# A decoder layer on eight cores: first chunk through the residual buffers, angles one chunk early, more second buffers

### Which function is being tuned?

```python
u = rmsnorm(x, g1); proj = u @ w_in            # conv gates, q, k/v for three branches, branch gates
y_conv = bg * conv3(cg * xin)                  # depthwise, 512 channels
q, k = rope(q), rope(k)                        # sines and cosines of positions
# attention, 8 heads of 64, 2 key groups: compressed (blocks of 32, stride 16) + selected
# (16 blocks of 64, chosen by the compressed branch's weights) + window of 512
y_att = g_c * o_cmp + g_s * o_slc + g_w * o_win
h1 = x  + rmsnorm(concat(rmsnorm(y_conv), rmsnorm(y_att)) @ w_out, p1)
h2 = h1 + rmsnorm(cross_attention(rmsnorm(h1), mem) , p2)   # 4 heads of 256
out = h2 + rmsnorm((silu(g) * up) @ w_down, p3)             # hidden width 2816
```

### What does the change do?

Twelve things, none of which alters what the layer computes. (1) Chunk 0 is read into H alone and normalised from there; TensorE transposes it, and the constants come behind it. (2) Mask, block and second-stage constants are loaded later; the four compressed masks become one, moved by a shifted identity. (3) The angles of chunk c+1 are made inside the selected branch of chunk c, at 0.15 of it (RT has its own room now); the sines stand behind the value projection, with 32 more columns for the compressed keys' positions. (4) The query columns are laid out so that a roped half goes to QS in one DMA instead of four. (5) NA is 4. (6) The convolution's half of the mixed rows (MTC), and gpost, have two buffers. (7) The last residual add writes FO, which is stored; H is refilled without waiting for the store. (8) At half time of the down product VectorE copies the banks first and ScalarE squares the copy. (9) The softmax denominators take one VectorE operation fewer in two branches. (10) The gate's 1 is added once. (11) Positions are loaded earlier. (12) The DMA scratch is set to 8192.

```diff
-NA, NB = 3, 5
+NA, NB = 4, 5
@@ attention_stages
-    add(0.2, "angles", c)
+    if c == 0:
+        add(0.2, "angles", 0)
     for blk in ("kc", "vc"):
         add(8 * MM_US, "proj", c, blk)
     for tt in range(4):
         add(1.1, "vg", c, tt)
+    add(0.0, "sines", c)
...
     if c + 1 < n:
+        ahead.append((0.15, (0.0, ("angles", c + 1))))
@@ tensor_program
-            pe.wait_ge(*ev.at("cast_consts"))
+            pe.wait_ge(*ev.at("cast_shift"))
             for stage, *a in order:
-                if stage == "turn" and a[0] != "a":
+                if stage == "turn" and (a[0] != "a" or a[1] == 0):
                     pe_turn(*a)
@@ act_unit
-            if kind == "a":
+            if kind == "a" and c == 0:
+                act.wait_ge(*ev.at("h", 0, tt))
+                src, n = H[:, tt, :], D
+            elif kind == "a":
@@ act_half
-                act.wait_ge(*ev.at("mm", "down", c, 0, 21, tt // 2))
-                act_square(B.of("down", c, 0, tt)[:, :], 512, 36 + 2 * tt, "fin", c, tt, 0)
+                act.wait_ge(*ev.at("bank_read", "down", c, 0, tt))
+                act_square(ACC[:, tt, :], 512, 36 + 2 * tt, "fin", c, tt, 0)
@@ sp_rope
             for x in range(2):
+                if i > 0:
+                    rows = slice(64 * (i - 1) + 32 * x, 64 * (i - 1) + 32 * x + 32)
+                    sp.dma_start(out=QS[rows, 4 * (i - 1):4 * i, :], in_=o[x][:, :]).then_inc(*ev.up("moved%d" % i, "moved", c, i, by=16))
+                    continue
@@ sync_program
-            sp_x(0)
-            sp_x(1)
+            for tt in range(4):
+                sp_h(0, tt)
+            for dst, src in ((gcols[:], gcols_d), (cols[:], cols_d), (cw[:], cw_d)):
+                sp.dma_start(out=dst, in_=src).then_inc(*ev.up("consts", "consts", by=16))
             sp_pos(0)
-            for dst, src in ((cols[:], cols_d), (gcols[:], gcols_d), (cw[:], cw_d), (pat[:], pat_d)):
-                sp.dma_start(out=dst, in_=src).then_inc(*ev.up("consts", "consts", by=16))
...
-                    sp.dma_start(out=out_d[c * CH + tt * 128:c * CH + (tt + 1) * 128, :], in_=H[:, tt, :]).then_inc(
+                    sp.dma_start(out=out_d[c * CH + tt * 128:c * CH + (tt + 1) * 128, :], in_=FO[tt][:, :]).then_inc(
                         *ev.up("store%d" % tt, "stored", c, tt, by=16))
-                    if tt > 0 and c + 1 < NCH:
-                        sp.wait_ge(*ev.at("stored", c, tt - 1))
-                        sp_h(c + 1, tt - 1)
+                    if c + 1 < NCH:
+                        sp_h(c + 1, tt)
@@ dve_angles
             if c > 0:
-                dve.wait_ge(*ev.at("unit", "ya", c - 1, 3))
+                dve.wait_ge(*ev.at("turned", "sel", c - 1, 1))
@@ dve_csum
-            if c > 0:
-                dve.wait_ge(*ev.at("mm", "out", 0, c - 1, 3, 1, 3))
+            if c > 1:
+                dve.wait_ge(*ev.at("mm", "out", 0, c - 2, 3, 1, 3))
```

More of the change, by code:

```diff
@@ L332, in dense_stages @@
     add(1.0, "finpost", c, 3)
-    add(0.0, "refill", c)
     return out
@@ L470, in lay_out @@
         B = ring("B", [psum("psb%d" % i) for i in range(4)])
-        ident = sb("ident_s", [128, 128], BF16); ones = sb("ones", [128, 128], BF16)
-        tri = sb("tri_s", [128, 256], BF16); cmpb = sb("cmpb_s", [128, 4 * CH], BF16)
+        shift = sb("shift_s", [128, 224], BF16); ident = shift[:, 96:224]; ones = sb("ones", [128, 128], BF16)
+        tri = sb("tri_s", [128, 256], BF16); cmpb = sb("cmpb_s", [128, CH], BF16)
         pat = sb("pat_s", [128, 256], F32)
         cols = sb("cols_s", [128, 4], F32); gcols = sb("gcols_s", [128, 40], F32); cw = sb("cw_s", [128, 12], F32)
-        gpost = sb("gpost_s", [128, D], F32)
+        gpost = [sb("gpost%d" % i, [128, D], F32) for i in range(2)]
         WG = sb("WG", [128, 8, 24], BF16)
@@ L489, in lay_out @@
         UT = sb("UT", [128, 8, CH], BF16); UTBF = sb("UTBF", [128, 8 * CH], BF16)
-        MT = sb("MT", [128, 8, CH], BF16); QS = sb("QS", [128, 8, CH], BF16)
+        MTC = [sb("MTC%d" % i, [128, 4, CH], BF16) for i in range(2)]; MTA = sb("MTA", [128, 4, CH], BF16); QS = sb("QS", [128, 8, CH], BF16)
         UA = ring("UA", [sb("UA%d" % i, [128, D], BF16) for i in range(2)])
@@ L498, in lay_out @@
         ZHIST = sb("ZHIST", [128, 4, 2], F32)
-        imp2 = sb("imp2", [128, 4, 64], F32)
-        mx = sb("mx", [128, 4, 16], F32); nbq = sb("nbq", [128, 4, 128], BF16)
+        mx = sb("mx", [128, 4, 16], F32)
         den = sb("den", [128, 4], F32); wgt = sb("wgt", [128, 4], F32); xden = sb("xden", [128, 4], F32)
-        INV = cols[:, 0:1]; SIGN = cols[:, 1:2]; EPSC = cols[:, 2:3]
+        INV = cols[:, 0:1]; INVC = cols[:, 3:4]; SIGN = cols[:, 1:2]; EPSC = cols[:, 2:3]
         st_r = ExitStack()
         with st_r:
-            COS = sb("COS", [128, CH], F32, st_r); SIN = sb("SIN", [128, CH], F32, st_r)
-            RT = [sb("RT%d" % i, [128, CH], F32, st_r) for i in range(4)]
-            ANGI = RT[1][:, :].bitcast(I32); POSI = ANGI
+            COS = sb("COS", [128, CH + 32], F32, st_r); SIN = sb("SIN", [128, CH + 32], F32, st_r)
+            RO = [[sb("RO%d%d" % (i, j), [128, CH], BF16, st_r) for j in range(2)] for i in range(2)]
             HTH = sb("HTH", [128, 64], F32, st_r); HU = sb("HU", [128, 64], F32, st_r); KR = sb("KR", [128, 64], F32, st_r)
-            RO = [[sb("RO%d%d" % (i, j), [128, CH], BF16, st_r) for j in range(2)] for i in range(2)]
+            sb("room_r", [128, 768], F32, st_r)
+            RT = [sb("RT%d" % i, [128, CH + 32], F32, st_r) for i in range(4)]
+            ANGI = RT[1][:, :].bitcast(I32); POSI = RT[1][:, 0:CH].bitcast(I32)
         st_v = ExitStack()
@@ L531, in lay_out @@
                 TH = [sb("TH%d" % i, [128, CH], F32, st_f) for i in range(2)]
+            st_o = ExitStack()
+            with st_o:
+                FO = [sb("FO%d" % i, [128, D], F32, st_o) for i in range(4)]
             st_m = ExitStack()
@@ L588, in pe_hb @@
             pe_weights("hb", kv, hc)
+            if (kv, hc) == (0, 0):
+                pe.wait_ge(*ev.at("cast_pes"))
             w3 = v3(w_of("w1", 0, kv, hc), 16, 128)
@@ L643, in pe_cv @@
             ps = pe_bank(O, "cv", c)
+            if c == 0:
+                pe.wait_ge(*ev.at("cast_more"))
             pe.wait_ge(*ev.at("hidden", c, 1, 1))
@@ L672, in pe_score @@
             if first:
-                if (br, c, h) == ("cmp", 0, 0):
-                    pe.wait_ge(*ev.at("cast_wide"))
+                if (br, h) == ("slc", 0) and c < 2:
+                    pe.wait_ge(*ev.at("cast_near" if c == 0 else "cast_far"))
                 if br == "cmp":
@@ L684, in pe_score @@
             if br == "cmp":
-                masks = [(cmpb[:, (c - 4 * j) * CH:(c - 4 * j + 1) * CH], slice(0, CH))] if c - 4 * j <= 3 else []
+                down = 32 * (c - 4 * j)
+                masks = [(shift[:, 96 - down:224 - down], cmpb[:, :], slice(0, CH))] if c - 4 * j <= 3 else []
                 lhsT, rhs = KCMP[g][:, j * 128:(j + 1) * 128], QS[:, h, qs]
@@ L688, in pe_score @@
                 d = (j - 4 * c) * 128
-                masks = [(tri[:, 0:128], slice(d, d + 128))] if j >= 4 * c else []
+                masks = [(ident, tri[:, 0:128], slice(d, d + 128))] if j >= 4 * c else []
                 if br == "slc":
@@ L694, in pe_score @@
                     if j < 4 * c:
-                        masks = [(tri[:, 128:256], slice(d + 512, d + 640))]
+                        masks = [(ident, tri[:, 128:256], slice(d + 512, d + 640))]
             ins = pe.matmul(ps[:, qs], lhsT, rhs, start=True, stop=not masks)
-            for m, cs in masks:
-                ins = pe.matmul(ps[:, cs], ident[:], m, start=False, stop=True)
+            for rows, m, cs in masks:
+                ins = pe.matmul(ps[:, cs], rows, m, start=False, stop=True)
             ins.then_inc(*ev.up("pe_score", "s", br, c, h, j))
@@ L760, in pe_out @@
             for k in (2 * q, 2 * q + 1):
-                ins = pe.matmul(ps[:, :], src[:, k, tt * 128:(tt + 1) * 128], w3[:, k % 4, :], start=(k == 0), stop=(k == 7))
+                ins = pe.matmul(ps[:, :], mixed_of(k)[:, tt * 128:(tt + 1) * 128], w3[:, k % 4, :], start=(k == 0), stop=(k == 7))
             ins.then_inc(*ev.up("pe_mm", "mm", "out", i, c, tt, hf, q))
@@ L962, in act_csum @@
         def act_csum(c):
+            act.wait_ge(*ev.at("consts"))
             act.wait_ge(*ev.at("mm", "ysum", c))
@@ L1005, in act_qx @@
                 act.wait_ge(*ev.at("mm", "qx", c, ct, 3))
+                if c > 0 and ct < 4:
+                    act.wait_ge(*ev.at("stored", c - 1, ct))
                 act.activation(out=QX[:, ct, :], in_=B.of("qx", c, ct)[:, :], func=AF.Copy).then_inc(*ev.up("act_qx", "bank_read", "qx", c, ct))
@@ L1048, in scalar_program @@
                     act_hb(*a)
-                elif stage == "angles":
-                    act_angles(*a)
+                elif stage == "sines":
+                    act_sines(*a)
                 elif stage == "proj":
```

(84 more changed lines are left out.)

93 lines of the change are left out of this document (46 added, 47 removed).

### What did one profiled run look like?

The page is one execution under the profiler, slowest core; times in us unless marked ns, Lnnn a source line. Parts: engine busy times, 40 slices in busy tenths (PEclk is TensorE's granted clock), DMA queues, the critical chain, the costliest instruction groups (busy, mean ns, idle before and its releaser), DMA issues.

```text
span 3052.0 us, 47951 instructions; the slowest of 8 cores (3021.4 to 3052.0 us)
## 1 busy us (share of the span) xinstructions
PE 2484.5 (81%) x18048; PEld 1298.4 (43%) x18048; DVE 1487.9 (49%) x3544; ACT 1511.5 (50%) x3080; POOL 278.7 (9%) x632
## 2 busy tenths in 40 slices
PE   2565779767997779968897889977799878998687
PEld 1242335333543345534554345543455434554343
DVE  4355564366535564266534564336643367322442
ACT  1153236324663256624675257752587626886321
POOL 1101011211001010020001100011000110001100
PEclk9786889888998889989999779988999989999899
DMA  7964759862245313561244513436123352222343
GB/s 137 200 130 110 186 134 206 213 199 79 91 142 160 128 56 110 140 188 62 95 124 121 168 49 98 128 111 178 70 71 121 104 171 63 70 88 95 109 139 123
DMA packets 162102, 379.12 MB, mean 124 GB/s; under 512 B 66896, under 2 KB 73680, under 8 KB 161744
## 3 DMA queue, kind: packets, MB, share of 16 engines
q1 hardware_dynamic: 134352, 282.80, 30.4%
q0 software_dynamic: 12400, 38.20, 7.9%
q10 hardware_dynamic: 15120, 55.06, 5.8%
HBM read 349.71 MB, written 48.76 MB: 131 GB/s over the span
## 4 chain that ended last, share of the span: by engine, by line
PE 62%; DVE 17%; DMA 9%; issue 5%; ACT 4%; POOL 2%; SPq 1%; DVEq 0%; ACTq 0%; POOLq 0%
PE psb L147 37%; PE pss L147 15%; PE pso L147 9%; DVE TH L127 3%; DMA UT<-UA 2%; DMA WA<-keep_a 2%; DVE H L119 2%; ACT junk L155 1%; DVE UTBF L119 1%; DVE OXA L123 1%; DVE RT L119 1%; DMA RT<-pos 1%; SPq L103 1%; DMA keep_b<-WB 1%; DMA WA<-wa 1%
## 5 line engine op out<-in xcount | busy, mean ns | idle before, releaser
L155 ACT ACTIVATE P<-pss 128x512 bf16<-128x512 f32 (+1 forms) x1728 | 896.5, 529 | 441.4 <-PE pss L147 412.4
L147 PE MATMUL psb<-UTBF,WB 128*128 128x512 bf16 (+1 forms) x3392 | 918.6, 382 | 21.6 <-DVE UTBF L119 21.6
L147 PE MATMUL pss<-QS,KE 128*128 128x512 bf16 (+3 forms) x1152 | 419.4, 364 | 16.9 <-ACT P L155 16.4
L147 PEld LDWEIGHTS psb<-UTBF,WB 128*128 128x128 bf16 x3392 | 298.6, 99 | 256.5 <-DVE UTBF L119 24.6
L147 PE MATMUL psb<-WB,AT 128*128 128x512 bf16 x1408 | 388.4, 384 | 14.9 <-DVE UTBF L115 11.5
L147 PEld LDWEIGHTS pso<-VV,P 128*128 128x128 bf16 x4224 | 275.0, 98 | 259.1 <-DVE part L119 20.5
L147 PE MATMUL pso<-VV,P 128*128 128x65 bf16 x4224 | 315.1, 194 | 19.8 <-DVE part L119 19.8
L147 PE MATMUL pss<-UT,WA 128*128 128x512 bf16 x640 | 194.1, 458 | 123.6 <-DVE UT L123 56.7
L127 DVE SCALAR_TENSOR_TENSOR TH<-TH,psb 128x512 f32<-128x512 f32 x176 | 120.8, 686 | 307.0 <-ACT TH L155 307.0
L155 ACT ACTIVATE junk<-psb 128x512 bf16<-128x512 f32 x192 | 114.6, 597 | 203.8 <-PE psb L147 201.0
L127 DVE SCALAR_TENSOR_TENSOR AT<-psb,TH 128x512 bf16<-128x512 f32 x176 | 121.6, 691 | 158.1 <-PE psb L147 156.4
(11 more groups left out here) (171 smaller groups left out, 3078.4 us busy)
## 6 DMA issues: line engine op xcount, KB each, us to landing
WB<-keep_b SPq DMA_DIRECT2D x322, 512.0 KB, 3.5
WA<-keep_a ACTq DMA_DIRECT2D x105, 512.0 KB, 4.9
WB<-wb POOLq DMA_DIRECT2D x46, 512.0 KB, 8.2
keep_b<-WB SPq DMA_DIRECT2D x46, 512.0 KB, 7.5
XT<-x SPq DMA_DIRECT2D x32, 512.0 KB, 4.5
H<-x SPq DMA_DIRECT2D x32, 512.0 KB, 7.7
out<-H SPq DMA_DIRECT2D x32, 512.0 KB, 3.3
gpost_s<-gpost SPq DMA_DIRECT2D x24, 512.0 KB, 9.6
```

The lines of the kernel that those rows point to most:

```text
L147: return self.carry(self.eng.matmul(*a, **k))
L155: return self.carry(self.eng.activation(**k))
```

### What were the times without the change?

| | before |
|---|---|
| time, median of 3 (us) | 3046.27 (3037.66 to 3378.11) |
| profiled execution: time, span (us) | 3053.12, 3052.0 |
| TensorE busy, weight loads busy | 2484.5 us (81%), 1298.4 us (43%) |
| VectorE, ScalarE, GpSimd busy | 49%, 50%, 9% |
| mean granted TensorE clock, cores 0 to 7 | 0.902 to 0.915 |
| HBM read, written | 349.71 MB, 48.76 MB |
| TensorE busy in 40 slices of 76 us, in tenths | 2565779767997768979897889977799878998687 |
| DMA busy in the same slices | 7964759862245313561244513436123352222343 |

### What happened to the run time?

Change in run time: -3.7%.

| | before | after |
|---|---|---|
| ratio of the time to before, 95% interval | | 0.9626 [0.9553, 0.97] |
| profiled execution: time, span (us) | 3053.12, 3052.0 | 2937.77, 2936.7 |
| spans of the eight cores (us) | 3021.4 to 3052.0 | 2899.4 to 2936.7 |
| mean granted TensorE clock, cores 0 to 7 | 0.902 to 0.915 | 0.917 to 0.931 |
| TensorE, VectorE, ScalarE busy | 81%, 49%, 50% | 84%, 50%, 51% |

The change makes the kernel 3.7% faster: 3046.27 x (1 - 0.9626) is 114 us. On the slowest core of each profile TensorE's busy time hardly moved (2484.5 to 2467.1 us), so what went is mostly waiting.

A forecast was written before the change was run, and what follows sets the result against it. TensorE, busy 81% of the 3052.0 us span, was taken as the bound, with gains only where it waits: 30 + 50 + 20 = 100 us, less 10 given back, forecasting 2956 us, range 2900 to 3015 us.

The forecast's parts named there:

- the start: Start of the kernel: rows straight from residual buffers, constants behind, TensorE transposing, chunk 0 read once, masks deferred; 30 us saved.
- the wait for the key copies: Seam of every chunk: TensorE waits 65.9 us for compressed-key copies behind both sines; early angles, later sines save about 50 us.
- the rest: ScalarE's 101.5 us wait for roped heads before the convolution: two large transfers, fourth weight buffer, second buffers; 20 us saved.
- 10 given back: Whole kernel: 10 us taken off the gain for new VectorE and TensorE work and the next wait behind.
- The way to the other side: Selected branch: VectorE's angle work delays TensorE as much as the seam saves, start stays bound by weight loads; about 3030 us.

### Why was the prediction right, and which steps of it were off?

The forecast was 2956 us, 2900 to 3015, faster by over 2% most likely. It was right in direction and size: the ratio of 0.9626 makes 2932 us of the 3046.27 before. Its sum was 30 us for the start, 50 for the wait for the key copies, 20 for the rest, less 10 given back. The terms came out otherwise: with the start put back the kernel lost 15 us, with the seam put back 77. That the total lies only 24 us from the forecast is in part luck, since a term that was too large stood beside one that was too small.

**The main cause of the gain is that the angles no longer stand in VectorE's list in front of one small copy at the seam of every chunk.** Before, the copy of one column of the compressed keys (0.2 us) stood behind the chunk's angles, which took VectorE from 1307.06 to 1314.67 us at chunk 4, and behind four post-norm operations of 2.8 us. ScalarE's copies of the keys wait for that column, and TensorE waits for the PSUM bank that they free: 70.1 us in all before (65.9 of it on one pair of banks), 17.3 after. The kernel after with only its angles put back in front of the column was 48 us slower than after (ratio to before 0.9783 against 0.9626); with the same angles at the same seam, but behind the column, it was as fast as after (0.9603). Between these two the post-norm operations change sides too, from chunk 2 on; at chunk 1, where there are none, the angles in front alone made TensorE wait 3.20 us, and behind not at all. Once the positions are early and the sines late, making the angles a chunk early is therefore one way to get the gain, and not what it needs.

**The step about the seam: TensorE waits for copies "which ScalarE does behind both sines", the sines wait for the angles, 50 us.** The angles as the origin were right, the path was half of it, and the size was too small. The forecast left out the second path, through the column, and in the kernel before that one ended last: at chunk 4 the sines held ScalarE until 1315.33 us, the column until 1317.56. With the sines alone back in front of the key copies, and the angles ready, TensorE's wait for the copies was 15.5 us against 16.8 after, and the time 10 us more, within the uncertainty. With the angles alone in front, and the sines late, the column by itself cost the 48 us. The rows of waits had named the sines' wait for the angles and not the column, because ScalarE was already held by the sines in front of it: its wait for the column was 21.5 us before, 69.5 after, and 129.3 once the sines stood elsewhere and the angles still in front. A kernel with late angles in which only the sines hold the copies was not tried. What positions and sines at the head add to the angles, 77 less 48 us, was not separated either (VectorE waits 16.0 us for the positions when everything is at the head, 9.6 before).

**Why 77 us and not 50.** The key wait fell from before to after by 70.1 - 17.3 = 52.8 us, just about the 50 forecast. With everything put back at the head it was 83.0 us, 12.9 more than before had, so 65.7 of the 77 us are this wait and part of the difference to 50 is only that this run is worse at the seam than the kernel before. The rest, 11 us, is within the uncertainty; but the rows show a cost that goes with the wait and that the forecast did not count, TensorE's clock. Busy time by engine, granted clock (the third number from the end), DMA share and GB/s, core 1, of before, during the wait and behind it:

```profile
1311.00:1319.30 8.30, 0.01 (x1) 0.01 (x1) 7.92 (x15) 2.77 (x6) 0.00 (x0) 0.66 0.12 50
1319.30:1331.20 11.90, 11.13 (x58) 5.86 (x59) 1.13 (x4) 4.11 (x18) 0.00 (x0) 0.66 0.96 263
```

and of after, around its own short wait and behind it:

```profile
1241.00:1247.00 6.00, 3.46 (x50) 2.99 (x47) 4.50 (x8) 1.85 (x6) 0.00 (x0) 1.00 0.99 262
1247.00:1253.50 6.50, 6.17 (x40) 3.34 (x41) 0.06 (x1) 4.60 (x16) 0.00 (x0) 1.00 0.98 303
```

Behind 8.48 us of idleness the granted clock was 0.66 over the next 11.9 us, a mean of its two levels of 1.2 and 2.4 GHz, and eight matmuls of 256 columns took 1.89 us; with a wait of 2.87 us the clock stayed at 1.00 and eight took 1.05. From the start of the last product of 512 columns before the wait to the first rotation the seam took 1331.16 - 1306.66 = 24.5 us before and 1253.44 - 1239.36 = 14.1 us after, 10.4 us less, of which the key waits are 6.4 (8.48 + 0.77 less 2.87). The Trainium skill, in "TensorE: Matmul & The Clock Gate", section "HAM oscillation — how this bites in real kernels", describes a wait between groups of matmuls after which the next group starts at the lower of the two clocks; the rows behind the 8.48 us agree.

**The start was expected to give 30 us and was over-sized: it gives 15.** The forecast put the first transposed chunk at about 30 us instead of 56.7, which is 27 us, said that not all of it would survive, and then counted 30. The first projection came at 35.55 us on core 1, since the last small constant, queued behind the four tiles of x, landed at 25.1 us and the gains need it. With chunk 0 put back on its old way the first projection came at 58.76 us, yet the time was only 15 us more than after (ratio 0.9675 against 0.9626). The two intervals overlap; the median span of the cores was 2927.9 to 2939.8 us against 2914.6 to 2917.0, so by these spans the old way costs 11 to 25 us. That TensorE's turn is the faster way was right: 1.05 us for eight blocks of 128 x 128 against 4.03 to 4.89 us for the transposing transfer in the run with the old way. The Trainium skill has the same order, in "VectorE: DVE Perf Modes", section "The three transpose paths": 390 ns against 1309 ns for one such block. Per block the rows show 0.13 us against 0.50 to 0.61 us; where they differ, the rows decide.

**The rest was expected to give 20 us, and only part of it was tried.** With the second buffers of the dense half out of use the kernel was 10 us slower than after (median span of the cores 2925.3 to 2934.0 us). ScalarE's wait for the roped heads fell only from 101.5 to 78.2 us. Seam, start and these buffers make 77 + 15 + 10 = 102 of the 114 us, if parts put back one at a time may be added; the single transfer of the roped heads, the fourth weight buffer and the shorter denominators were not undone, so the last 12 us have no owner, and are less than the uncertainty of the ratios.

**The 10 us given back were not found.** TensorE's wait for the rotation grew from 19.2 to 34.0 us on core 1, but not by the work moved into the selected branch: it was 34.1 us too with the angles back at the head, and 12.5 of the 14.8 us stand in chunks 0 and 1 (16.1 us there after, 3.6 before). Why is open.

**The way to the other side, angles in the selected branch delaying TensorE, did not happen**: with the angles directly behind the columns, where nothing is added to that branch, the ratio was 0.9603, no faster than after by more than the interval allows.

### What carries over to other kernels?

When one engine waits for another, read on through the second engine's list to the last small thing that it needs, and see what that stands behind in its own engine's order: here an operation of 0.2 us behind 7.6 us of unrelated work. With the positions early and the sines late, that order cost 48 us over the kernel, and moving the work behind the small operation was enough. In the kernel before, moving the column alone would not have been: from its rows at chunk 4 I estimate that it would have freed ScalarE only 2.2 us earlier (1315.33 instead of 1317.56), since the sines held it as well. A wait reported for the nearest engine can hide a second one of nearly the same length behind it, which shows only when the first is taken away. Where lists are sorted by weights, compare the whole order of two kernels and not only the stage that was moved: here four post-norm operations moved with the angles. Price a wait of TensorE with the slower matmuls behind it, from the same trace.

### What did the runs show of the hardware that was not expected?

A constant of 6 KB, issued behind four transfers of 512 KB and beside the first weights, took 21.00 us to land after the change; before, one of 128 KB behind two such transfers and the positions took 17.88 us. That what stands in front of them is the reason was not tried by itself. The clock after a wait: 0.66 over 11.9 us behind an idle stretch of 8.48 us, but 1.00 behind one of 2.87 us. The length of the last wait does not settle it: at chunk 3 of after TensorE waited only 2.10 us, and the clock behind it was 0.50 and the eight matmuls took 1.89 us. What came before was much alike at both: at chunk 3 TensorE had idled 4.87 us until 896.47 us, then worked through, with the clock at 0.50 to 900.0 us and 0.91 to 905.7; at chunk 4 it had idled 4.40 us until 1235.94, then worked through, at 0.55 to 1239.3 us and 1.00 to 1244.4. What parts the two is open.

```profile
905.70:907.86 2.16, 0.06 (x4) 0.01 (x1) 0.42 (x2) 1.54 (x5) 0.00 (x0) 1.00 0.97 370
907.86:911.00 3.14, 3.14 (x19) 1.86 (x20) 0.00 (x0) 2.33 (x13) 0.00 (x0) 0.50 0.90 282
```
